# Seven block products in place of eight in the gated feed-forward networks, with the weight-block sums on VectorE

**Profile.** How to read it: one execution, slowest core, us unless ns; L and a number is a source line. 1 busy time by engine, 2 the same in 40 slices (tenths; PEclk the granted TensorE clock), 3 DMA queues, 4 the chain that set the end, 5 groups by cost and what they waited for, 6 DMA issues and landing times.

```text
span 2419.9 us, 28651 instructions
## 1 busy us (share of the span) xinstructions
PE 2386.0 (99%) x11134; PEld 1944.4 (80%) x11134; DVE 1448.5 (60%) x1994; ACT 873.7 (36%) x1230; POOL 22.7 (1%) x39
## 2 busy tenths in 40 slices
PE   8999999999999999999999999999999999999998
PEld 7887888888887887888887786888888777888886
DVE  6997646444446846444446725565566776665566
ACT  4455445222223834322223625422122465222122
POOL 0000000000000000000000000000000000000000
PEclk9999999999999999999999999999999999999999
DMA  5222312322222211222222220233333211222221
GB/s 183 105 101 92 122 35 105 114 104 88 103 88 103 77 64 70 105 97 94 97 94 102 77 105 35 83 109 118 120 112 120 87 53 64 93 96 95 104 90 66
DMA packets 38811, 228.06 MB, mean 94 GB/s; under 512 B 8837, under 2 KB 8917, under 8 KB 12496
## 3 DMA queue, kind: packets, MB, share of 16 engines
q1 hardware_dynamic: 31680, 219.17, 25.3%
q0 software_dynamic: 7056, 7.86, 1.3%
HBM read 221.71 MB, written 5.24 MB: 94 GB/s over the span
## 4 chain that ended last, share of the span: by engine, by line
PE 86%; DVE 7%; ACT 5%; issue 1%; DMA 1%; SPq 0%; DVEq 0%; ACTq 0%
PE bank L710 85%; DVE w_lo L2074 2%; ACT w_hi L1483 1%; DMA w_raw<-weights_in 1%; ACT xs L1564 1%; ACT xh L1502 1%; DVE xl L2089 1%; DVE cacc L2310 1%; PE bank L1414 1%; DVE xs L2204 0%; DVE xs L2184 0%; ACT pr L1806 0%; DVE sum_x L2096 0%; DVE sum_q L2103 0%; DVE xs L2160 0%
## 5 line engine op out<-in xcount | busy, mean ns | idle before, releaser
L2074 DVE TENSOR_TENSOR w_lo<-w_raw,w_hi 128x2048 fp32r<-128x2048 f32 x200 | 458.2, 2291 | 372.7 <-ACT w_hi L1483 372.6
L710 PE MATMUL bank<-xh,w_hi 128*128 128x512 f32 x1408 | 553.6, 393 | 13.3 <-DVE w_lo L2532 6.7
L710 PE MATMUL bank<-xl,w_hi 128*128 128x512 f32 x1408 | 548.9, 390 | 0.0
L710 PE MATMUL bank<-xh,w_lo 128*128 128x512 f32 x1408 | 548.8, 390 | 0.0
L1483 ACT ACTIVATE w_hi<-w_raw 128x2048 fp32r<-128x2048 f32 x200 | 381.6, 1908 | 400.1 <-PE bank L710 394.1
L2160 DVE TENSOR_TENSOR xs<-xs,bank 128x512 f32<-128x512 f32 x448 | 294.5, 684 | 102.1 <-PE bank L710 101.1
L710 PEld LDWEIGHTS bank<-xh,w_hi 128*128 128x128 f32 x1408 | 264.8, 188 | 77.2 <-DVE w_lo L2532 6.7
L710 PEld LDWEIGHTS bank<-xh,w_lo 128*128 128x128 f32 x1408 | 264.8, 188 | 55.4
L710 PEld LDWEIGHTS bank<-xl,w_hi 128*128 128x128 f32 x1408 | 265.0, 188 | 54.3 <-issue 0.5
L710 PE MATMUL bank<-yh,w_hi 128*128 128x512 f32 x576 | 227.2, 394 | 0.4 <-DVE w_lo L2074 0.3
L710 PE MATMUL bank<-yl,w_hi 128*128 128x512 f32 x576 | 224.3, 389 | 0.0
(11 more groups left out here) (299 smaller groups left out, 2868.3 us busy)
## 6 DMA issues: line engine op xcount, KB each, us to landing
w_raw<-weights_in SPq DMA_DIRECT2D x204, 1024.0 KB, 4.8
rel_scratch<-vt POOLq DMA_DIRECT2D x8, 384.0 KB, 19.9
bias<-rel_scratch POOLq DMA_DIRECT2D x8, 256.0 KB, 3.2
y_out<-xs SPq DMA_DIRECT2D x8, 256.0 KB, 2.2
xs<-x_in SPq DMA_DIRECT2D x3, 512.0 KB, 8.7
mk<-mem_in POOLq DMA_DIRECT2D x1, 1024.0 KB, 7.3
window<-consts_in POOLq DMA_DIRECT2D x1, 576.0 KB, 6.4
xs<-x_in SPq DMA_DIRECT2D x2, 256.0 KB, 4.5
```

The lines of the kernel that those rows point to most:

```text
L710: return pe.matmul(dst, a, b, start=start, stop=stop)
L2074: dve.tensor_tensor(w_lo[:, slot(c), :], w_raw[:, c % 2, :], w_hi[:, slot(c), :].bitcast(F32), ALU.subtract)\
```

**Old kernel.**

| what | before |
|---|---|
| median time of 3 runs | 2422.66 us |
| the profiled execution's own span | 2419.9 us |
| TensorE matmul busy (PE) | 2386.0 us, 99% |
| weight loads busy (PEld) | 1944.4 us, 80% |
| VectorE busy (DVE) | 1448.5 us, 60% |
| ScalarE busy (ACT) | 873.7 us, 36% |
| GpSimd busy (POOL) | 22.7 us, 1% |
| chain that ended last: TensorE's share | 86% |
| VectorE busy between 500 and 560 us (inside the first gated network) | 25.25 of 60.00 us |
| ScalarE busy in the same stretch | 15.91 of 60.00 us |

**Task.**

```python
D_MODEL, SEQ = 1024, 512
D_FF = 2816

def swiglu_ffn(x, w_gate, w_up, w_down):
    return (jax.nn.silu(x @ w_gate) * (x @ w_up)) @ w_down

for l in range(2):
    ...                                   # mixer, cross attention, norms
    y = swiglu_ffn(x, ffn_wg[l], ffn_wu[l], ffn_wd[l])
    x = layer_norm(ALPHA * x + y, ln_ffn_g[l], ln_ffn_b[l])
```

**Modification.** From the second chunk on, gate and up of a chunk are taken together as a product of 2 x 2 blocks: tokens early and late (256 each) by input features low and high (512 each). Each unit of weights holds quadrants in a new order. Seven products of blocks, each of 168 / 7 = 24 matmuls of 256 columns, take the place of eight blocks' worth (96 matmuls of 512 columns). Two of the seven weight operands are plain quadrants, five are sums or differences of quadrants; VectorE forms these (`unit_sum`), ScalarE rounds them, VectorE takes the rest (`unit_part`). The operands of a product lie in a ring of three. The token sums are formed once in a layer by GpSimd (`gated_sums`). The results of three products are copied out of the banks by ScalarE, the other four are added by VectorE into `gu`. The loop over pairs of chunks is unrolled. The down weights have a raw buffer of their own, and the two raw buffers of gate and up are loaded again after the last sum of a chunk. The first chunk of a layer stays whole.

```diff
+            for n in range(2, N_UNITS):
+                before = RAW_BEFORE[n]
+                if before in PAIRED:
+                    name, c = PAIRED[before]
+                    sp.wait_ge(sem["sum_made"], SUM[name, c, PRODUCTS - 1] + 1)
+                    sp.wait_ge(sem["part_lo"], PART[name, c, 1] + 1)
+                elif n in (down_unit("ffn0", 0), down_unit("ffn1", 0)):
+                    sp.wait_ge(unit_used, nth(n - 4) + 1)
+                else:
+                    sp.wait_ge(w_lo_ready, nth(before) + 1)
+                load(n)
...
+        def ring(name, c, j):
+            g = (PRODUCTS * (c - 1) + j) % RING
+            if g == 0:
+                return ring_hi[:, :], ring_lo[:, :]
+            a, s = slice((g - 1) * UNIT // 2, g * UNIT // 2), 1 - W_SLOT[UNITS[name] + 1]
+            return w_hi[:, s, a], w_lo[:, s, a]
+
+        def quadrant(q):
+            return w_raw[:, :, q * T:(q + 1) * T]
+
+        def sum_of(key):
+            return (sq if SUM[key] % 2 else sums)[:, :, :]
...
+            def sum_tokens(name, s, a, b, op):
+                k, t = a
+                k_, t_ = b
+                to = (name, "x", s)
+                n = SUM[to]
+                if n >= 2:
+                    pool.wait_ge(sem["part_lo"], SUM_PART[n - 2] + 1)
+                pool.tensor_tensor(sum_of(to).rearrange("p w (k t) -> p (w k) t", k=2), xs[:, k, t], xs[:, k_, t_], op)\
+                    .then_inc(sem["sum_made"], 1)
+
+            def gated_sums(name, norms):
+
+                pool.wait_ge(sem["xn_ready"], norms * KT)
+                sum_tokens(name, 2, (low, late), (high_, late), ALU.add)
+                sum_tokens(name, 5, (low, early), (high_, early), ALU.add)
+                sum_tokens(name, 1, (low, early), (high_, late), ALU.add)
+                pool.wait_ge(sem["sum_made"], SUM[name, 1, 3] + 1)
+                sum_tokens(name, 7, (high_, early), (high_, late), ALU.subtract)
+                sum_tokens(name, 6, (low, late), (low, early), ALU.subtract)
...
+                def product(c, j, s):
+                    key = (name, "p", c, j)
+                    pe.wait_ge(sem["part_lo"], PART[name, c, j] + 1)
+                    wait_free(pe, key)
+                    wh, wl = ring(name, c, j)
+                    h, l = operand(s)
+                    for u in range(2):
+                        for k in range(KT // 2):
+                            a = slice(u * T + k * P, u * T + (k + 1) * P)
+                            last = mm3(bank(key)[:, u * 256:(u + 1) * 256], (wh[:, a], wl[:, a]), (h[:, k, :], l[:, k, :]),
+                                       k == 0, k == KT // 2 - 1)
+                    full(last, key)
+
+                whole("g", UNITS[name], ready)
+                whole("u", UNITS[name] + 1)
+                for c in range(1, FFN_CHUNKS):
+                    for j, s in enumerate((2, 5, 1, 4, 3, 7, 6)):
+                        product(c, j, s)
+                    down(name, c - 1, down_unit(name, c - 1), c - 1)
+                down(name, FFN_CHUNKS - 1, down_unit(name, FFN_CHUNKS - 1), FFN_CHUNKS - 1)
...
+                def unit_part(c, j):
+                    key = (name, c, j)
+                    g = PRODUCTS * (c - 1) + j
+                    if g >= RING:
+                        before = (g - RING) // PRODUCTS + 1, (g - RING) % PRODUCTS
+                        wait_full(act, (name, "p", *before))
+                    elif g:
+                        act.wait_ge(unit_used, nth(U) + (own_slot == W_SLOT.get(U)))
+                    if j >= 2:
+                        act.wait_ge(sem["sum_made"], SUM[key] + 1)
+                        src = sum_of(key)
+                    else:
+                        for n in (U + 3 * c - 1, U + 3 * c):
+                            act.wait_ge(raw_loaded[RAW_SLOT[n]], 16 * RAW_COUNT[n])
+                        src = quadrant(3 * j)
+                    give(act.activation(ring(name, c, j)[0].rearrange("p (u n) -> p u n", u=2), src, ACT.Copy), "part_hi")
+
+                def product_out(c, j, f, t):
+                    key = (name, "p", c, j)
+                    drain(key, gu[:, :, f, t], bank(key)[:, :].rearrange("p (u t) -> p u t", u=2))
+
+                def gate(c, f):
+
+                    for j in ((3, 5), (4, 6))[f]:
+                        wait_drained(act, (name, "p", c, j))
+                    g = gu[:, gate_side(name, c), f, :]
+                    give(act.activation(g, g, ACT.Silu), "sil_ready")
+
+                def hidden(c, m):
+                    if c:
+                        act.wait_ge(sem["fh_ready"], products_out(name, c) + m + 1)
+                    else:
+                        wait_drained(act, (name, "u", m))
+                    give(act.activation(fhh[:, c % 2, m, :], gu[:, gate_side(name, c), m, :], ACT.Copy), "hh_ready")
+
+                for s in (2, 5, 1):
+                    token_part(s)
+                for m in range(2):
+                    drain((name, "g", m), gu[:, 0, m, :], bank((name, "g", m))[:, :], ACT.Silu)
+                for j in range(RING):
+                    unit_part(1, j)
+                for m in range(2):
+                    hidden(0, m)
+                for c in range(1, FFN_CHUNKS):
+                    act.wait_ge(sem["h_ready"], 2 * (base + c))
+                    product_out(c, 0, 0, late)
+                    unit_part(c, 3)
+                    split_hi(down_unit(name, c - 1))
+                    if c == 1:
+                        act.wait_ge(unit_used, nth(U + 1) + 1)
+                        for s in (7, 6):
+                            token_part(s)
+                    product_out(c, 1, 1, early)
+                    unit_part(c, 4)
+                    product_out(c, 2, 0, early)
+                    unit_part(c, 5)
+                    unit_part(c, 6)
+                    if c + 1 < FFN_CHUNKS:
+                        unit_part(c + 1, 0)
+                        unit_part(c + 1, 1)
+                    gate(c, 0)
+                    if c + 1 < FFN_CHUNKS:
+                        unit_part(c + 1, 2)
+                    gate(c, 1)
+                    for m in range(2):
+                        hidden(c, m)
...
+                def unit_part(c, j):
+                    key = (name, c, j)
+                    h, l = ring(name, c, j)
+                    dve.wait_ge(sem["part_hi"], PART[key] + 1)
+                    give(dve.tensor_tensor(l.rearrange("p (u n) -> p u n", u=2), sum_of(key) if j >= 2 else quadrant(3 * j),
+                                           h.bitcast(F32).rearrange("p (u n) -> p u n", u=2), ALU.subtract), "part_lo")
+
+                def unit_sum(c, j):
+                    key = (name, c, j)
+                    a, b, op = {2: (0, 3, ALU.add), 3: (2, 0, ALU.subtract), 4: (1, 3, ALU.subtract), 5: (2, 3, ALU.add),
+                                6: (0, 1, ALU.add)}[j]
+                    if j == 2:
+                        for n in (U + 3 * c - 1, U + 3 * c):
+                            dve.wait_ge(raw_loaded[RAW_SLOT[n]], 16 * RAW_COUNT[n])
+                    dve.wait_ge(sem["sum_made"], SUM[key])
+                    dve.wait_ge(sem["part_lo"], SUM_PART[SUM[key] - 2] + 1)
+                    dve.tensor_tensor(sum_of(key), quadrant(a), quadrant(b), op).then_inc(sem["sum_made"], 1)
+
+                def quarter(f, t):
+                    return gu[:, :, f, t]
+
+                def add_product(c, j, f, t):
+                    key = (name, "p", c, j)
+                    return dve.tensor_tensor(quarter(f, t), quarter(f, t), bank(key)[:, :].rearrange("p (u t) -> p u t", u=2), ALU.add)
+
+                def from_copies(c):
+
+                    for j in range(3):
+                        wait_drained(dve, (name, "p", c, j))
+                    steps.step(dve.tensor_tensor(quarter(1, late), quarter(0, early), quarter(0, late), ALU.subtract))
+                    steps.step(dve.tensor_tensor(quarter(0, early), quarter(0, early), quarter(1, early), ALU.subtract))
+
+                def add_to_two(c, j, first, second):
+
+                    wait_full(dve, (name, "p", c, j))
+                    steps.wait()
+                    steps.step(add_product(c, j, *first))
+                    free(add_product(c, j, *second), (name, "p", c, j))
+
+                def add_to_one(c, j, f, t, behind):
+                    wait_full(dve, (name, "p", c, j))
+                    steps.wait()
+                    wait_drained(dve, (name, "p", c, behind))
+                    free(add_product(c, j, f, t), (name, "p", c, j))
+
+                def hidden(c, m):
+                    dve.wait_ge(sem["sil_ready"], products_out(name, c) + m + 1)
+                    g = gate_side(name, c)
+                    give(dve.tensor_tensor(gu[:, g, m, :], gu[:, g, m, :], gu[:, 1 - g, m, :], ALU.mult), "fh_ready")
+
+                def first_hidden(m):
+                    key = (name, "u", m)
+                    wait_full(dve, key)
```

(158 more changed lines are left out.)

353 lines of the change are left out of this document (219 added, 134 removed).

**Estimate beforehand.** The prediction took VectorE's work and order, with its wait for weight loads, to bound the changed chunks. To 2422.7 us it added 15 for the chunks and 10 for token sums: about 2447 us, range 2402 to 2495.

**After the run.** The edit cost 1.7% of the run time.

The changed kernel takes 2464.02 us (median of 4 runs, 2459.18 to 2466.64), against 2421.93 us of the kernel before on the same chip. The ratio is 1.0171, 95% interval 1.0157 to 1.0185: it is 1.7% slower. The profiled execution of the changed kernel was the fastest of its four (2459.18 us); its span is 2457.0 us, 37.1 us more than the one before.

A forecast was written before the change was run, and what follows sets the result against it.

The forecast's parts named there:

- TensorE's gain: Gated networks: 168 matmuls at 0.12 us replace 96 at 0.227, saving 1.6 us a chunk, 32 us over 20 chunks.
- The cause in the middle: Changed chunks: VectorE, with 29 to 30 us of work, idles about 2.5 us behind weight loads and empties down banks late.
- The size in the middle: Changed chunks: 32.7 us each without semaphores, some 33.4 with them; 20 x 0.75 = 15 us lost.
- semaphores: Changed chunks: synchronisation between engines, forecast to raise a chunk from 32.7 to some 33.4 us.
- The seams: First changed chunk of each layer: waits for token sums on GpSimd, some 5 us each, 10 us in the sum.
- The wait in the first changed chunk: First changed chunk of each layer: it waits for token sums on GpSimd, some 5 us each.
- The strongest way to the other side: Two loads land in under 6 us, VectorE keeps pace: chunk 31.3 us, kernel about 2403; chance of over 0.2% faster 0.25.

**Why the prediction was right in its direction and low in its size.**

The main cause of the slowdown is the two ends, or seams, of each gated network: from its start to its first changed chunk, and behind its last chunk. There TensorE stands still for operands that VectorE has not finished, and mostly runs at half its clock afterwards. Of the 37 us that the span grew by, 34 lie there. Three changes at the seams, each made alone, took 15.6, 6.8 and 11.2 us off the kernel (told below). The saving that the seven products bring in the middle was at the same time used up by waits for VectorE.

- TensorE's gain was forecast at 1.6 us a chunk, 32 us in all, from a start every 0.12 us at 256 columns. The rate held: 168 such matmuls start 0.120 us apart. None of it reached the time: in a chunk of 32.5 us TensorE twice waited for a bank of the down products that VectorE had not yet emptied, and its starts there came 1.3 us late in all, most of what lies above the 31.0 us forecast for TensorE alone.
- The cause in the middle was forecast right: VectorE, with 29 to 30 us of work in a chunk, would idle 2.5 us behind the two weight loads, and TensorE would wait for the down banks. It was 28 us of work, and 2.5 to 2.8 us of idling in most chunks. Moving two of VectorE's operations, and ScalarE's roundings for them, behind the work that was ready took 14.2 us off the kernel, and most chunks then took 31.9 us with the same work.
- The size in the middle was wrong. 0.75 us lost a chunk, 15 us in all, were forecast; 0.2 and 0.13 us were measured, 3 us in all. The forecast had followed the order through to 32.7 us and then added 0.7 for semaphores: the chunks took 32.8, so that addition was not there. Before the change they took 32.64.
- The seams were mis-sized, and this is the step that failed. They were put at 10 us, for a wait for token sums on GpSimd in the first changed chunk of each network; 34 us were measured. Three things were missing from the sum. First, all down units share one split buffer, so the last one can only be split after the one ahead is used: TensorE stood 4.4 us in each network. With the last one put into the other buffer and split sooner, the kernel took 2448.5 us, 15.6 less. Second, GpSimd's sums slow VectorE itself: a subtraction took 2.33 us in place of 0.69, and the split of the second unit 4.47 in place of 2.29, which TensorE waited for. With the sums on VectorE the kernel took 2457.2 us, 6.8 less. Third, TensorE's granted clock fell to 1.2 GHz around five of the six waits at the seams, 27 us in the two networks, which cost about 11 us; no such stretch was there before.
- The wait in the first changed chunk, the one seam that was forecast at some 5 us a network, was 4.9 and 7.4 us, but mostly not for the cause named. With the token sums moved from GpSimd to VectorE it was not shorter, 13.0 us in all. It comes mostly from the rounding and the rests of the last two token operands: without these operands it fell to a total of 1.7 us, and the kernel took 2452.9 us, 11.2 less.
- So 2447 us came near 2464 partly by luck, with two errors that partly cancelled: 12 us too much in the middle, some 24 too little at the seams. Together they lead to 2459 us, the time of the profiled execution.
- The strongest way to the other side was that the loads land in time and a chunk takes 31.3 us. No run reached that; the best chunks took 31.9 us. With the buffer, the engine of the token sums and the order all changed the kernel took 2429.9 us, still above before; with the two token operands left out as well it was 2419.0.

With the order changed, two waits for down banks still make 0.76 us of what a chunk of 31.89 us takes above the 31.06 of TensorE's starts alone. What stays open is how far another order on VectorE could remove these, and why the stretches at the lower clock grew longer at one seam after another had been mended.

**What to carry to other kernels.**

When a faster algorithm trades TensorE time for VectorE time, count VectorE's work per stage first, and then go through its order: an operation that stands in front of a load holds back everything behind it. Size the first and the last trip of a loop by themselves, since a buffer that is free in time in the middle may not be free at the end. On a kernel whose TensorE never stops, price each new wait with the slow clock that can come after it.

**What the runs showed of the hardware.**

- An addition or subtraction of 128x1024 on GpSimd took 2.38 to 3.31 us, VectorE's took 1.22; and a two-input VectorE subtraction that ran beside it took 2.33 us in place of 0.69. Moving an operation to the idle GpSimd was not free for VectorE.
- The granted clock fell to the lower level after or during five of six waits of 2.7 to 7.4 us, and stayed there while TensorE worked again: 512-column matmuls then started 0.43 us apart (at 428.68 and 429.11 us) in place of 0.227. The Trainium skill, page "TensorE: Matmul & The Clock Gate", section "What's actually happening", says that the gate follows how busy TensorE has been of late; the rows agree. With the last down unit in the other buffer it fell also in the middle of a network, behind a wait of 1.84 us (0.66 from 1267 to 1272 us). How long the low clock lasted differed from run to run of similar kernels.
